# Gate and up projections of a decoder layer as seven half products, with one multiply of each block on GpSimd

## What was changed

Gate and up of a block are a 2 x 2 product: rows gate and up, columns the two token halves, and the 2048 input features in two halves summed over. The new form makes the four results from seven products of 8 matmuls each (Winograd's form of Strassen) where there were eight: P1 = A11 B11, P2 = A12 B21, P3 = S4 B22, P4 = A22 T4, P5 = S1 T1, P6 = S2 T2, P7 = S3 T3. VectorE makes four sums S of the weights of each block (128 x 1024, bfloat16), four sums T of the tokens once a pass (128 x 4096, bfloat16), and the results' sums from the banks. The multiply of the second token half goes to GpSimd, in its queue behind the issue of a weight load. The first one or two blocks of each pass stay as they were (PLAIN). In pass 1 the T's take HP's place, so HP is stored to memory ahead of each quarter of the x_own load, and loaded back after the last block of pass 1. The change also moves small buffers. The first down projection chunk of a group waits for each hidden block by itself.

```diff
...
+PLAIN = (1, 2, 1)
...
+    hs_d = nc.dram_tensor("hspill", [16, 128, TOK], BF16, kind="Internal").ap()
...
-        H = bf(o_HR, 16384).rearrange("p (c t) -> p c t", c=16)
+        H = bf(o_HR, 16384).rearrange("p (t c x) -> p t c x", t=2, c=16)
+        B11, B21, B12, B22 = [bf(o_HR + i * 4096, 4096) for i in range(4)]
+        TB = [[None] + [bf(o + i * 4096, 4096) for i in range(4)] for o in (o_HPR, o_HPR, o_XR2)]
+        PRE = fp(o_HR + 8192, 512)
+        PRE7 = fp(o_HR + 9216, 512)
...
+        SX = [bf(m + i * 3072, 3072) for i in range(2)]
...
+            def seven_products(p, f, j):
+                w, sx = weights(('gu', f, j, p)), SX[j % 2]
+                a11, a12, s1, a22 = [w[:, i * 1024:(i + 1) * 1024] for i in range(4)]
+                s3, s2, s4 = [sx[:, i * 1024:(i + 1) * 1024] for i in range(3)]
+                tb = TB[p]
+                def product(n, bank, left, right, onto=False):
+                    for k in range(8):
+                        mm = e.matmul(PS[bank], left[:, k * 128:(k + 1) * 128], right[:, k * 512:(k + 1) * 512],
+                                      start=k == 0 and not onto, stop=k == 7, skip_group_check=onto)
+                    mm.then_inc(done('pr', p, j, n), 1)
+                first = j == PLAIN[p]
+                e.wait_ge(*after('silu', p, j - 1, 0))
+                product(1, 0, a11, B11)
+                if first:
+                    e.wait_ge(*after('silu', p, j - 1, 1))
+                    e.wait_ge(*after('T', p, 4))
+                else:
+                    e.wait_ge(*after('u2', p, j - 1))
+                e.wait_ge(*after('S', p, j, 2))
+                product(6, 1, s2, tb[2])
+                e.wait_ge(*after('p1', p, j))
+                product(2, 0, a12, B21, onto=True)
+                e.wait_ge(*after('actb', p, j - 1, 0))
+                product(7, 2, s3, tb[3])
+                e.wait_ge(*(after(*activated(p, j - 1, 1)) if first else after('silu', p, j - 1, 1)))
+                product(5, 3, s1, tb[1])
+                e.wait_ge(*after('u3', p, j))
+                product(4, 2, a22, tb[4], onto=True)
+                e.wait_ge(*after('c22', p, j))
+                e.wait_ge(*after('S', p, j, 4))
+                product(3, 3, s4, B22, onto=True)
...
-                            e.wait_ge(*after('actb', p, g * GJ + nj - 1, 1))
-                            if g == 0:
-                                e.wait_ge(*after('ms', site, 1))
...
+                                if c == 0:
+                                    e.wait_ge(*after(*activated(p, g * GJ + jj, t)))
...
+                    e.wait_ge(*after('pr', p, j, 1))
+                    if j == PLAIN[p]:
+                        e.wait_ge(*after('T', p, 1))
+                    else:
+                        e.wait_ge(*after('c12', p, j - 1))
+                    e.activation(out=PRE, in_=PS[0], func=AF.Copy).then_inc(done('p1', p, j), 1)
+                    e.wait_ge(*after('pr', p, j, 2))
+                    e.wait_ge(*after('actb', p, j - 1, 0))
+                    e.activation(out=SG[0], in_=PS[0], func=AF.Silu).then_inc(done('silu', p, j, 0), 1)
+                    e.wait_ge(*after('c12', p, j))
+                    e.wait_ge(*after(*activated(p, j - 1, 1)))
+                    e.activation(out=SG[1], in_=PS[3], func=AF.Silu).then_inc(done('silu', p, j, 1), 1)
...
+            def token_sums(p, site):
+                tb = TB[p]
+                e.wait_ge(*after('nrm', site, 1, 15))
+                if p == 1:
+                    for q in range(4):
+                        e.wait_ge(M.sem(f'hs{q}'), 16)
+                e.tensor_tensor(out=tb[3], in0=B22, in1=B12, op=ALU.subtract).then_inc(done('T', p, 3), 1)
+                e.tensor_tensor(out=tb[1], in0=B12, in1=B11, op=ALU.subtract).then_inc(done('T', p, 1), 1)
+                e.wait_ge(*after('T', p, 1))
+                e.tensor_tensor(out=tb[2], in0=B22, in1=tb[1], op=ALU.subtract).then_inc(done('T', p, 2), 1)
+                e.wait_ge(*after('T', p, 2))
+                e.tensor_tensor(out=tb[4], in0=B21, in1=tb[2], op=ALU.subtract).then_inc(done('T', p, 4), 1)
+            def weight_sums(p, j, which):
+                i = WIDX[('gu', 2 if p == 2 else 1, j, p)]
+                w, sx = WSL[i % NS], SX[j % 2]
+                a11, a12, a21, a22 = [w[:, n * 1024:(n + 1) * 1024] for n in range(4)]
+                s3, s2, s4 = [sx[:, n * 1024:(n + 1) * 1024] for n in range(3)]
+                if 3 in which:
+                    e.wait_ge(M.sem(f'w{i % NS}'), 16 * (i // NS + 1))
+                    if j - 2 >= PLAIN[p]:
+                        e.wait_ge(*after('pr', p, j - 2, 3))
+                    e.tensor_tensor(out=s3, in0=a11, in1=a21, op=ALU.subtract).then_inc(done('S', p, j, 3), 1)
+                    e.tensor_tensor(out=a21, in0=a21, in1=a22, op=ALU.add).then_inc(done('S', p, j, 1), 1)
+                if 2 in which:
+                    e.wait_ge(*after('S', p, j, 1))
+                    e.tensor_tensor(out=s2, in0=a21, in1=a11, op=ALU.subtract).then_inc(done('S', p, j, 2), 1)
+                if 4 in which:
+                    e.wait_ge(*after('S', p, j, 2))
+                    e.tensor_tensor(out=s4, in0=a12, in1=s2, op=ALU.subtract).then_inc(done('S', p, j, 4), 1)
+            def combined(p, j, after_group, ahead):
+                jj = j % GJ
+                e.wait_ge(*after('p1', p, j))
+                e.wait_ge(*after('pr', p, j, 6))
+                e.tensor_tensor(out=PRE, in0=PS[1], in1=PRE, op=ALU.add).then_inc(done('u2', p, j), 1)
+                if ahead:
+                    weight_sums(p, ahead, (1, 3))
+                e.wait_ge(*after('u2', p, j))
+                e.wait_ge(*after(*activated(p, j - 1, 1)))
+                e.wait_ge(*after('pr', p, j, 7))
+                e.tensor_tensor(out=PRE7, in0=PS[2], in1=PRE, op=ALU.add).then_inc(done('u3', p, j), 1)
+                e.wait_ge(*after('u3', p, j))
+                e.wait_ge(*after('pr', p, j, 5))
+                e.tensor_tensor(out=PRE7, in0=PS[3], in1=PRE7, op=ALU.add).then_inc(done('c22', p, j), 1)
+                if ahead:
+                    weight_sums(p, ahead, (2,))
+                e.wait_ge(*after('pr', p, j, 4))
+                e.tensor_tensor(out=PS[2], in0=PS[2], in1=PRE, op=ALU.add).then_inc(done('c21', p, j), 1)
+                e.wait_ge(*after('c21', p, j))
+                e.wait_ge(*after('silu', p, j, 0))
+                if after_group:
+                    e.wait_ge(*after('dn', p, j // GJ - 1, 15, 1))
+                e.tensor_tensor(out=ACTB[:, jj, tsl(0)], in0=PS[2], in1=SG[0], op=ALU.mult).then_inc(done('actb', p, j, 0), 1)
+                e.wait_ge(*after('pr', p, j, 3))
+                e.tensor_tensor(out=PS[3], in0=PS[3], in1=PRE, op=ALU.add).then_inc(done('c12', p, j), 1)
+                if ahead:
+                    weight_sums(p, ahead, (4,))
...
+                token_sums(p, site)
                 for g in range(NG):
                     for j in group(p, g):
+                        after_group = j == g * GJ and g > 0
+                        if j >= PLAIN[p]:
+                            if after_group:
+                                weight_sums(p, j, (1, 2, 3, 4))
+                            combined(p, j, after_group, j + 1 if j + 1 in group(p, g) else None)
+                            continue
...
+                        if j == 0:
+                            weight_sums(p, PLAIN[p], (1, 2, 3, 4))
...
+                if i >= NS and WORDER[i - NS][0] == 'gu' and WORDER[i - NS][2] >= PLAIN[WORDER[i - NS][3]]:
+                    _, _, j, p = WORDER[i - NS]
+                    e.wait_ge(*after('c22', p, j))
+                    e.wait_ge(*after('silu', p, j, 1))
+                    if j % GJ == 0 and j > 0:
+                        e.wait_ge(*after('dn', p, j // GJ - 1, 15, 1))
+                    e.tensor_tensor(out=ACTB[:, j % GJ, tsl(1)], in0=PRE7, in1=SG[1], op=ALU.mult).then_inc(done('actq', p, j, 1), 1)
...
                         e.wait_ge(*after('nrm', site, 1, 4 * q + 3))
+                        e.dma_start(out=hs_d[4 * q:4 * q + 4].rearrange("c p t -> p c t"), in_=HP[:, 4 * q:4 * q + 4, :]
+                                    ).then_inc(M.sem(f'hs{q}'), 16)
...
+            for q in range(4):
+                e.wait_ge(M.sem(f'hs{q}'), 16)
+            e.wait_ge(*after('pr', 1, NJ - 1, 3))
+            e.dma_start(out=HP, in_=hs_d.rearrange("c p t -> p c t")).then_inc(M.sem('hback'), 16)
...
```

More of the change, by code:

```diff
@@ L129, with activated @@
 FNUM = {f: n for n, f in enumerate(FILLS)}
+def activated(p, j, t):
+    return ('actq' if t == 1 and j >= PLAIN[p] else 'actb', p, j, t)
 def behind(hd):
@@ L207, in emit @@
         RS = [fp(m + i * 1024, 512) for i in range(2)]
-        P2 = fp(m, 2048); m += 2048
+        SX = [bf(m + i * 3072, 3072) for i in range(2)]
+        P2 = fp(m + 4096, 2048)
+        P1 = [None, bf(m, 2048)]; m += 2048
```

(68 more changed lines are left out.)

## The program it belongs to

```python
def swiglu(h, w_gate, w_up, w_down):
    return (jax.nn.silu(h @ w_gate) * (h @ w_up)) @ w_down
# h: 2048 features, w_gate and w_up: 2048 x 5504, w_down: 5504 x 2048
x = x + 0.5 * swiglu(rms_norm(x, ffn1_norm[l]), ...)   # first
...
x = x + 0.5 * swiglu(rms_norm(x, ffn2_norm[l]), ...)   # last
```

## Where the time went without the edit

| | |
|---|---|
| time, median of three runs | 4963.75 us |
| span of the profiled execution, slowest core (core 2) | 5061.3 us |
| span of core 5 in it, with its granted TensorE clock | 4959.1 us, 0.963 |
| TensorE matmuls on core 2 | 4659.0 us, 92% of the span |
| weight loads (overlapping) on core 2 | 2257.4 us |
| VectorE / ScalarE / GpSimd busy on core 2 | 1256.5 / 690.6 / 263.5 us |
| share of the core 2 chain at L348 (gate and up) | 37% |

### Its profile

The page is one execution under the profiler, slowest core; times in us unless marked ns, Lnnn a source line. Parts: engine busy times, 40 slices in busy tenths (PEclk is TensorE's granted clock), DMA queues, the critical chain, the costliest instruction groups (busy, mean ns, idle before and its releaser), DMA issues.

```text
span 5061.3 us, 56292 instructions; the slowest of 8 cores (4950.6 to 5061.3 us)
## 1 busy us (share of the span) xinstructions
PE 4659.0 (92%) x22976; PEld 2257.4 (45%) x22976; DVE 1256.5 (25%) x1802; ACT 690.6 (14%) x1246; POOL 263.5 (5%) x490
## 2 busy tenths in 40 slices
PE   4999999977999999899989989999997789999995
PEld 1444444432444444465656645544443334444442
DVE  2010111042111120434444452211113431111113
ACT  1000000011000000133333330000101120000001
POOL 0000000000000000000000000000000000000000
PEclk8888899988999999999999999999998789999997
DMA  4343243443353543441111123444454423534533
GB/s 113 56 70 62 46 86 65 77 79 91 60 95 60 90 76 60 81 94 34 26 26 34 22 38 67 76 79 77 78 120 89 75 50 57 96 62 81 85 55 95
DMA packets 83065, 351.85 MB, mean 70 GB/s; under 512 B 8064, under 2 KB 10368, under 8 KB 62720
## 3 DMA queue, kind: packets, MB, share of 16 engines
q0 software_dynamic: 69984, 303.72, 35.2%
q1 hardware_dynamic: 12832, 44.53, 2.7%
HBM read 635.13 MB, written 16.78 MB: 129 GB/s over the span
## 4 chain that ended last, share of the span: by engine, by line
PE 89%; DVE 5%; DMA 2%; issue 2%; ACT 1%; DVEq 0%; another core or an unknown queue 0%; ACTq 0%; SPq 0%; POOLq 0%
PE ps L348 37%; PE ps L365 18%; PE ps L373 11%; PE ps L390 5%; PE ps L417 4%; PE ps L398 4%; DVE arena L802 3%; PE ps L404 2%; PE ps L414 2%; PE ps L427 1%; PE ps L442 1%; DMA arena<-x_oth 1%; DVE arena L799 1%; PE ps L436 1%; PE ps L607 1%
## 5 line engine op out<-in xcount | busy, mean ns | idle before, releaser
L348 PE MATMUL ps<-arena 128*128 128x512 bf16 x8256 | 1870.2, 392 | 46.1 <-DVE arena L802 46.1
L348 PEld LDWEIGHTS ps<-arena 128*128 128x128 bf16 x8256 | 827.5, 100 | 1086.8 <-issue 306.0
L365 PE MATMUL ps<-arena 128*128 128x512 bf16 x4128 | 925.8, 389 | 18.9 <-DVE arena L815 18.9
L365 PEld LDWEIGHTS ps<-arena 128*128 128x128 bf16 x4128 | 410.7, 100 | 534.0 <-issue 132.3
L373 PE MATMUL ps<-arena 128*128 128x512 bf16 x2688 | 582.3, 380 | 4.6 <-DVE arena L972 3.7
L815 DVE TENSOR_TENSOR arena<-ps,arena 128x512 bf16<-128x512 f32 x258 | 166.4, 686 | 1689.9 <-PE ps L348 1689.9
L1039 POOL DMA_DIRECT2D arena<-wbig x485 | 262.6, 542 | 4713.6 <-PE ps L348 1984.1
L646 ACT ACTIVATE arena<-ps 128x512 f32<-128x512 f32 x258 | 140.3, 594 | 2451.1 <-PE ps L348 2451.1
L822 DVE SCALAR_TENSOR_TENSOR arena<-ps,arena 128x512 f32<-128x512 f32 x384 | 247.4, 686 | 696.5 <-PE ps L365 696.5
L373 PEld LDWEIGHTS ps<-arena 128*128 128x128 bf16 x2688 | 263.3, 98 | 323.3 <-issue 7.9
L390 PE MATMUL ps<-arena 128*128 128x512 bf16 x1024 | 239.0, 392 | 18.0 <-DVE arena L951 17.2
(11 more groups left out here) (86 smaller groups left out, 1685.4 us busy)
## 6 DMA issues: line engine op xcount, KB each, us to landing
arena<-wbig POOLq DMA_DIRECT2D x157, 1024.0 KB, 9.3
arena<-wbig POOLq DMA_DIRECT2D x136, 512.0 KB, 4.9
arena<-wbig POOLq DMA_DIRECT2D x144, 352.0 KB, 4.8
arena<-wbig POOLq DMA_DIRECT2D x48, 320.0 KB, 4.7
arena<-x_oth SPq DMA_DIRECT2D x4, 2048.0 KB, 46.7
arena<-x_own SPq DMA_DIRECT2D x4, 2048.0 KB, 16.4
xspill<-arena SPq DMA_DIRECT2D x1, 8192.0 KB, 39.7
arena<-xspill SPq DMA_DIRECT2D x4, 2048.0 KB, 26.4
```

The lines of the kernel that those rows point to most:

```text
L348: mm = e.matmul(PS[2 * a + t], bv[:, a, kc, :], H[:, kc, tsl(t)], start=kc == 0, stop=kc == 15)
L365: mm = e.matmul(PS[b + t], bv[:, jj, :], ACTB[:, jj, tsl(t)], start=jj == 0, stop=jj == nj - 1)
```

## Expected

The prediction took TensorE as the bound in the feed-forward passes. Its terms, 4964 - 216 - 15 + 24 + 10 + 15, made 4782 us; with up to 15 us less for bfloat16 sums it took 4776 us, range 4745 to 4830.

## Timing with the edit

Faster: a run takes 4.1% less time than it did.

The changed kernel takes 4759.5 us where the kernel before takes 4963.8 us, a ratio of 0.9588 (95% interval 0.9567 to 0.9609): 204 us or 4.1% faster.

A forecast was written before the change was run, and what follows sets the result against it.

The forecast's parts named there:

- The main cause: Feed-forward passes: 125 of 129 blocks take 56 matmuls in place of 64, 1000 fewer on TensorE, 216 us gained.
- No wait inside a block: Changed blocks: VectorE's bank passes and weight sums, 9.3 us, stay under TensorE's 12.1 us, so no wait is expected.
- The group ends: First down-projection chunk of twelve groups: the 19.0 us wait for the last multiply is covered by other blocks, 15 us gained.
- The starts: Nine later group starts wait for weight sums, 24 us lost; first blocks of passes 0 and 2 wait behind token sums, 10 us.
- allowed up to 15 us for this: Sums of bfloat16 alone, if faster than the float32 row: up to 15 us less than the summed time.
- The load between the passes: Between the passes: 4 MB of stores ahead of the x_own load in the same queue, another 15 us of TensorE wait.
- The reload of the stored norm output: Loading HP back: hidden behind the last down projection, no cost.
- The feared way to a slower kernel: GpSimd's multiply over 8 us delays product 4 some 1.8 us in 125 blocks, about 4985 us; unlikely (any slower outcome: 0.05).
- raw sum: Whole kernel: 4964 less the two gains plus the costs at starts and load, 4782 us, before the bfloat16 allowance.

## Looking back

### Why the prediction held, and which terms were off

**The main cause.** The kernel is 204 us faster because TensorE, which bounds the feed-forward passes at full clock, runs 1000 matmuls fewer: in 125 of 129 blocks seven products of 8 matmuls replace eight. The prediction put this at 216 us. Running one product twice in each changed block, so that a block again has 64 matmuls and all else of the change stays, brought the time from 4759.5 to between 4974 and 4977 us: the median core took 214.6 us more, and the whole gain was gone.

**No wait inside a block.** The prediction said that VectorE's six passes over the banks and four weight sums, 9.3 us at most, fit in TensorE's 12.1 us a block. They take 4 times 0.68 and 6 times 0.69 us, 6.9 us, and TensorE is busy for 99% of the stretch from 400 to 650 us, as before. That the added matmuls cost their full time shows the same thing.

**The group ends.** The first down-projection chunk now waits block by block. The prediction counted 15 us of the 19.0 us that TensorE idled there; all 19.0 us went. This wait alone in the kernel before gave 20 us (ratio 0.9959, 0.9935 to 0.9983).

**The starts: the term that was mis-sized.** The prediction charged 24 us for nine group starts (the first block of each later group of a pass), where TensorE waits for three weight sums behind the last update of x, and 10 us for the first changed blocks of passes 0 and 2, behind the token sums. The group starts cost 14.3 us and the two pass starts 2.6 us, together 16.9 us, half of 34 us. The mechanism was right: moving the sums ahead of the last down-projection update took the stop from 16.9 to 2.6 us, and the time to 4740 to 4744 us. The duration was wrong. The prediction had no row of a bfloat16 sum, and bounded it by a 1024-element float32 instruction at 1.29 us, and a token sum of 4096 elements by 5 us. They take 0.68 and 2.29 us. It gave the sums at a group start 3.4 to 5.5 us and charged the middle; they took 3.5 us with the last update, the lower end, and 1.6 us of it stay behind product 1 where 2.7 us were charged. The Trainium skill, "VectorE: DVE Perf Modes", section "The perf-mode tier table", says that a two-tensor operation on bfloat16 in SBUF runs at twice the float32 rate. The trace agrees: 3072 more bfloat16 elements cost 1.61 us, 0.52 ns each, while float32 two-tensor operations of 390 and 260 elements take 564 and 429 ns, 1.04 ns for each element more (one operand of these is in a bank). The prediction allowed up to 15 us for this and took 6 us of it; the error is 17 us.

**The load between the passes.** The prediction charged 15 us for the 4 MB of stores of the norm's output ahead of the loads of x_own, the core's own tokens, in one queue. TensorE's wait for the last of these loads grew from 21.7 to 39.6 us, 17.9 us. With the same stores behind the loads it was 22.0 us, and the kernel took 4740 to 4741 us. The stores cost by their place, not by their bytes. The reload of the stored norm output, which the prediction put at nothing, did cost nothing: it landed 32.7 us after its issue, inside the last down projection of the pass, and no engine's wait was put down to it.

**GpSimd's multiply.** The feared way to a slower kernel was a multiply of over 8 us on GpSimd. It takes 1.26 us, and with it back on VectorE the kernel took 4757 us (one time), the same. The prediction priced this way at 4985 us; its own 1.8 us in each of 125 blocks on top of 4776 us make 5001 us, and nothing else hangs on that number. The change's second half is neutral: it takes 10 us of 250 off VectorE, which is not the bound. The Trainium skill, "GPSIMD Engine Reference", section 3.1 ("Elementwise"), gives GpSimd about twice VectorE's time for a float32 addition of two tensors; the trace agrees for this multiply, with 1.26 against 0.69 us, 1.8 times.

**The sum.** 215.8 + 19.0 - 16.9 - 17.9 is 200.0 us by the trace of core 5, whose span fell by 201.1 us; the time fell by 204 us. The last 3 to 4 us are not assigned, and some us of other differences cancel in that span. The prediction's raw sum was 4782 us, 22 us too high: 17 us in the starts, 4 us in the group ends, 3 us the other way in the load, and the unassigned 4 us. Its 4776 us was 17 us too high.

### What to carry to other kernels

Where one engine is at full clock and 99% busy, count its instructions: here work removed from it was gained one for one, in an order that left each added step elsewhere about a product's time (1.7 us) of room. How little room would do was not tried. Look for the loss at the seams, where that order breaks: the first block of a group, and a store put in front of a load that is waited for. They cost 14 and 18 us here, and moving a few instructions got each of them back; the two moves were tried one at a time, not together.

Before an engine's help is counted as part of a gain, move it back: the multiply on GpSimd was worth nothing. Letting the first down-projection chunk wait block by block was worth 20 us without any of the new arithmetic. In the changed kernel it is worth 62 us, since the new chain behind the last product is longer and the stops also cost clock.

### What the hardware showed unexpectedly

A stop of TensorE can cost more than its length. In the changed kernel with the old wait at group ends, twelve stops of 3.3 us (39.5 us) were followed by matmuls at a lower clock, 0.59 in the 3 us after one of them, and the 4128 matmuls of the down projection were busy for 22.0 us more (915.0 against 893.0 us): 1.8 us of clock for each stop. At a stop of 1.6 us at a group start of the changed kernel the granted clock stayed at 1.00, as the window over it shows, and it was 1.00 in the next 9 us too:

```profile
306.00:311.00 5.00, 3.40 (x17) 1.40 (x16) 3.87 (x6) 0.60 (x1) 0.53 (x1) 1.00 0.98 147
```

The Trainium skill, "TensorE: Matmul & The Clock Gate", section "What's actually happening", calls the throttled clock the default, which "activity releases"; the fall behind the stops and the return to 1.00 agree with it. The twelve stops of 1.6 us at the group ends of the kernel before cost no clock either: the matmuls behind them were busy for 892.9 us with these stops and without. Lengths between 1.6 and 3.3 us were not tried.

The second surprise is small: between the passes, with earlier transfers of 1 and 2 MB under way on the queue, the issue of the next one held the issuing engine for 3.6 to 6.8 us, where the first four took 0.4 to 0.6 us each. The stores are not needed for that: at the start of the kernel, where the queue holds loads alone, the issue of one load of x took 25.9 us. What sets the length is not shown.
